# Key norms of a bidirectional recurrence: whole-tile products with a block matrix in place of compact sums and their spreading

### What is the reference?

```python
def heads(t):
    return t.reshape(2, B, L, H, N)          # 2 directions, L = 512, H = 8, N = 64

kk = heads(k * k_k)
kk = kk / jnp.maximum(jnp.sqrt(jnp.sum(kk * kk, axis=-1, keepdims=True)), 1e-12)
k = heads(k * (1.0 + (a - 1.0) * k_a))
...
sa = jnp.einsum('dbhvk,dbhk->dbhv', S, kk_t)
S = (S * w_t[..., None, :] - sa[..., :, None] * (kk_t * a_t)[..., None, :]
     + v_t[..., :, None] * k_t[..., None, :])
```

### What was edited?

`ssq` becomes one product of the 128x128 block matrix (ones where two channels share a head) with the tile of squares for each direction, 128x512 into banks 6 and 7, so that every channel already holds its head's sum. Clip (PSUM to SBUF), root and reciprocal then run on 128x512 for each direction in the tile `SQ`. The products `rn` go away; `kk` reads `SQ` from SBUF. `bon` takes over the wait for the tanh tiles that `rn` had.

```diff
--- before.py
+++ after.py
@@ -1457,10 +1457,10 @@
                     nc.vector.tensor_tensor(cx.oT[:, 4 + k, :], parts[k], y.u[:, k, :], ALU.mult)
 
 
-RW_PREP_ACT = "zr0 zr1 zv0 zv1 zk0 zk1 sq0 sq1 tw0 ta0 root tw1 ta1 af0 af1 lw0 lw1 ein0 en0 ein1 en1"
-RW_PREP_DVE = ("mr0 mr1 mv0 mv1 mk0 mk1 clip recip kk0 kk1 kd0 kd1 scan0 scan1 rk0 rk1 bv0 bv1 badd "
+RW_PREP_ACT = "zr0 zr1 zv0 zv1 zk0 zk1 sq0 sq1 tw0 ta0 root0 root1 tw1 ta1 af0 af1 lw0 lw1 ein0 en0 ein1 en1"
+RW_PREP_DVE = ("mr0 mr1 mv0 mv1 mk0 mk1 clip0 clip1 recip0 recip1 kk0 kk1 kd0 kd1 scan0 scan1 rk0 rk1 bv0 bv1 badd "
                "abx0 aby0 abx1 aby1 q20 q21 rs0 rs1 bb0 bb1 ks0 ks1")
-RW_PREP_PE = "w0 a0 ssq w1 a1 rn0 rn1 bon0 bon1"
+RW_PREP_PE = "w0 a0 ssq0 ssq1 w1 a1 bon0 bon1"
 RW_CHAIN = " ".join(f"s{j}q{q}" for j in range(NCH) for q in range(2))
 RW_SOLVE_PE = ("gb0 gx gb1 tr0 tr1 tr2 tr3 f1 tr4 tr5 tr6 tr7 x1 f2 gk0 gk1 x2 f3 x3 f4 x4 f5 x5 kv uw0 uw1 tq0 tq1 "
                "cc yc " + RW_CHAIN + " qs")
@@ -1501,7 +1501,6 @@
         K, V, BB = (both(n, [P, L]) for n in ("K", "V", "BB"))
         ABR = both("ABR", [P, TT, 2, P])
         AB, RS = ([ABR[q][:, :, e, :] for q in range(2)] for e in range(2))
-        rec = sb("rec", [P, 2, TT, 2])
         bonus = both("bonus", [P, L])
         pend = both("pend", [P, 2, NCH])
 
@@ -1625,37 +1624,23 @@
                     else:
                         pass
                 else:
-                    pe.wait_ge(pd.sem, pd.value("clip", m))
+                    pe.wait_ge(pd.sem, pd.value("clip1", m))
                 nc.tensor.matmul(ps[:, 6, :], wa_up[0:64, q, cols], low[0:64, q, :], start=True, stop=True)\
                     .then_inc(pp.sem, pp.one(f"w{q}", m))
                 if q == 0:
                     if m:
                         pe.wait_ge(sa.sem, sa.value("tr7", m - 1))
-                else:
-                    pe.wait_ge(pa.sem, pa.value("ta0", m))
                 nc.tensor.matmul(ps[:, 7, :], wa_up[64:128, q, cols], low[64:128, q, :], start=True, stop=True)\
                     .then_inc(pp.sem, pp.one(f"a{q}", m))
             if part == "ssq":
-                pe.wait_ge(pa.sem, max(pa.value("sq1", m), pa.value("tw0", m)))
                 for q in range(2):
-                    for t in range(TT):
-                        mm = nc.tensor.matmul(ps[:, 6, (q * TT + t) * 2:(q * TT + t) * 2 + 2], SQ[q][:, t * P:(t + 1) * P],
-                                              cx.blk64[:, 0:P:64], start=True, stop=True)
-                mm.then_inc(pp.sem, pp.one("ssq", m))
-            if part == "rn":
-                pe.wait_ge(pd.sem, pd.value("recip", m))
-                for q in range(2):
-                    bank = 7 - q
-                    pe.wait_ge(pa.sem, pa.value(("ta1", "tw1")[q], m))
-                    for t in range(TT):
-                        for h in range(2):
-                            wide = rec[:, q, t, h:h + 1].to_broadcast([P, 64])
-                            mm = nc.tensor.matmul(ps[64 * h:64 * h + 64, bank, t * P:(t + 1) * P], wide, cx.ident[:],
-                                                  start=True, stop=True)
-                    mm.then_inc(pp.sem, pp.one(f"rn{q}", m))
+                    pe.wait_ge(pa.sem, max(pa.value(f"sq{q}", m), pa.value(("tw0", "ta0")[q], m)))
+                    nc.tensor.matmul(ps[:, 6 + q, :], cx.blk64[:], SQ[q][:], start=True, stop=True)\
+                        .then_inc(pp.sem, pp.one(f"ssq{q}", m))
             if part == "bon":
                 for q in range(2):
                     pe.wait_ge(pd.sem, pd.value(f"rk{q}", m))
+                    pe.wait_ge(pa.sem, pa.value(("ta1", "tw1")[q], m))
                     if q and m >= 2:
                         pe.wait_ge(la.sem, la.value("affine", m - 2))
                     nc.tensor.matmul(ps[:, 7 - q, :], cx.blk64[:], SQ[q][:], start=True, stop=True)\
@@ -1804,8 +1789,6 @@
                             mm = nc.tensor.matmul(ps[r, A2[q], n * 64:n * 64 + 64], KA[q][r, n, :], Vt[q][r, t, h, :],
                                                   start=True, stop=True)
             mm.then_inc(sp_.sem, sp_.one("kv", m))
-            prep_tensor(pe, m + 1, "rn")
-
             pe.wait_ge(sd.sem, sd.value("in1", m))
             pe.wait_ge(sa.sem, sa.value("kv1", m))
             for q in range(2):
@@ -1924,8 +1907,9 @@
                     nc.scalar.activation(LW[q][:], LW[q][:], ACT.Identity, bias=cx.ones[:, 0:1])\
                         .then_inc(pa.sem, pa.one(f"lw{q}", m))
             if part == "root":
-                act.wait_ge(pd.sem, pd.value("clip", m))
-                nc.scalar.activation(rec[:], rec[:], ACT.Sqrt).then_inc(pa.sem, pa.one("root", m))
+                for q in range(2):
+                    act.wait_ge(pd.sem, pd.value(f"clip{q}", m))
+                    nc.scalar.activation(SQ[q][:], SQ[q][:], ACT.Sqrt).then_inc(pa.sem, pa.one(f"root{q}", m))
             if part == "exp":
                 for q in range(2):
                     act.wait_ge(pd.sem, pd.value(f"scan{q}", m))
@@ -2030,18 +2014,17 @@
                                                    in1=dst[q][:, b], op0=ALU.mult, op1=ALU.add)\
                         .then_inc(pd.sem, pd.one(f"{part}{q}", m))
             if part == "clip":
-                dve.wait_ge(pp.sem, pp.value("ssq", m))
-                if m:
-                    dve.wait_ge(pp.sem, pp.value("rn1", m - 1))
-                nc.vector.tensor_scalar(rec[:].rearrange("p q t h -> p (q t h)"), ps[:, 6, 0:16], 1e-24, None, ALU.max)\
-                    .then_inc(pd.sem, pd.one("clip", m))
+                for q in range(2):
+                    dve.wait_ge(pp.sem, pp.value(f"ssq{q}", m))
+                    nc.vector.tensor_scalar(SQ[q][:], ps[:, 6 + q, :], 1e-24, None, ALU.max).then_inc(pd.sem, pd.one(f"clip{q}", m))
             if part == "recip":
-                dve.wait_ge(pa.sem, pa.value("root", m))
-                nc.vector.reciprocal(rec[:], rec[:]).then_inc(pd.sem, pd.one("recip", m))
+                for q in range(2):
+                    dve.wait_ge(pa.sem, pa.value(f"root{q}", m))
+                    nc.vector.reciprocal(SQ[q][:], SQ[q][:]).then_inc(pd.sem, pd.one(f"recip{q}", m))
             if part == "kk":
                 for q in range(2):
-                    dve.wait_ge(pp.sem, pp.value(f"rn{q}", m))
-                    nc.vector.scalar_tensor_tensor(out=KK[q][:], in0=K[q][:], scalar=column(cx, "k_k", m), in1=ps[:, 7 - q, :],
+                    dve.wait_ge(pd.sem, pd.value(f"recip{q}", m))
+                    nc.vector.scalar_tensor_tensor(out=KK[q][:], in0=K[q][:], scalar=column(cx, "k_k", m), in1=SQ[q][:],
                                                    op0=ALU.mult, op1=ALU.mult).then_inc(pd.sem, pd.one(f"kk{q}", m))
                 for q in range(2):
                     dve.wait_ge(pa.sem, pa.value(f"af{q}", m))
@@ -2053,6 +2036,7 @@
                     nc.vector.tensor_tensor_scan(T1[q][:, v], fresh[:], LW[q][:, v], 0.0, ALU.mult, ALU.add)\
                         .then_inc(pd.sem, pd.one(f"scan{q}", m))
                 dve.wait_ge(pd.sem, pd.value("kd1", m))
+                dve.wait_ge(pd.sem, pd.value("kk1", m))
                 for q in range(2):
                     nc.vector.scalar_tensor_tensor(out=SQ[q][:], in0=R[q][:], scalar=half[:, 4, m:m + 1], in1=K[q][:],
                                                    op0=ALU.mult, op1=ALU.mult).then_inc(pd.sem, pd.one(f"rk{q}", m))
@@ -2241,7 +2225,7 @@
         with nc.Block() as block:
             @block.tensor
             def _(pe):
-                for part in ("wa0", "ssq", "wa1", "rn", "bon"):
+                for part in ("wa0", "ssq", "wa1", "bon"):
                     prep_tensor(pe, 0, part)
                 for m in range(HP):
                     solve_tensor(pe, m)
```

### What did one profiled run look like?

The page is one execution under the profiler, slowest core; times in us unless marked ns, Lnnn a source line. Parts: engine busy times, 40 slices in busy tenths (PEclk is TensorE's granted clock), DMA queues, the critical chain, the costliest instruction groups (busy, mean ns, idle before and its releaser), DMA issues. The chain is left out here.

```text
span 3310.1 us, 50960 instructions
## 1 busy us (share of the span) xinstructions
PE 3045.4 (92%) x21910; PEld 2363.7 (71%) x21910; DVE 1610.3 (49%) x2276; ACT 1294.7 (39%) x1991; POOL 118.4 (4%) x215
## 2 busy tenths in 40 slices
PE   7996787799999898999999988899999898989999
PEld 5753666677777776677777776577888775678887
DVE  5313665455354448745454448654333467553332
ACT  3213343243233433743233344555333336544241
POOL 0200000010000000010000010100000100000000
PEclk9997778799999999999999989999999999999999
DMA  4310000154553222254543221012332320032322
GB/s 140 102 51 17 4 4 4 66 162 131 176 155 122 73 89 83 72 157 139 178 140 134 81 89 53 1 46 84 101 98 93 97 80 1 1 99 93 102 91 88
DMA packets 224241, 289.10 MB, mean 87 GB/s; under 512 B 7968, under 2 KB 163912, under 8 KB 217873
## 3 DMA queue, kind: packets, MB, share of 16 engines
q1 hardware_dynamic: 213728, 226.26, 21.8%
q0 software_dynamic: 8704, 55.39, 4.9%
q10 hardware_dynamic: 1584, 4.19, 0.3%
HBM read 281.62 MB, written 2.10 MB: 86 GB/s over the span
## 5 line engine op out<-in xcount | busy, mean ns | idle before, releaser
L226 DVE TENSOR_TENSOR weights_low_all<-weights,weights_high_all 128x2048 fp32r<-128x2048 f32 x196 | 450.0, 2296 | 584.8 <-ACT weights_high_all L220 577.2
L220 ACT CAST weights_high_all<-weights 128x2048 fp32r<-128x2048 f32 x196 | 373.6, 1906 | 575.2 <-PE ps L234 573.1
L232 PE MATMUL ps<-ffn_h_high,weights_high_all 128*128 128x512 f32 x704 | 278.4, 395 | 0.9 <-DVE weights_low_all L226 0.9
L233 PE MATMUL ps<-ffn_h_low,weights_high_all 128*128 128x512 f32 x704 | 274.9, 390 | 0.0
L234 PE MATMUL ps<-ffn_h_high,weights_low_all 128*128 128x512 f32 x704 | 274.8, 390 | 0.0
L232 PE MATMUL ps<-mlp_h_high,weights_high_all 128*128 128x512 f32 x512 | 200.8, 392 | 3.5 <-DVE weights_low_all L226 1.8
L234 PE MATMUL ps<-mlp_h_high,weights_low_all 128*128 128x512 f32 x512 | 199.4, 389 | 0.0
L233 PE MATMUL ps<-mlp_h_low,weights_high_all 128*128 128x512 f32 x512 | 199.3, 389 | 0.0
L232 PE MATMUL ps<-weights_high_all,mlp_hid_high 128*128 128x512 f32 x512 | 199.2, 389 | 0.0
L233 PE MATMUL ps<-weights_low_all,mlp_hid_high 128*128 128x512 f32 x512 | 199.2, 389 | 0.0
L234 PE MATMUL ps<-weights_high_all,mlp_hid_low 128*128 128x512 f32 x512 | 199.2, 389 | 0.0
(11 more groups left out here) (549 smaller groups left out, 6232.6 us busy)
## 6 DMA issues: line engine op xcount, KB each, us to landing
mod_w<-in_w_mod POOLq DMA_DIRECT2D x48, 1024.0 KB, 5.1
weights<-in_ffn_w_up SPq DMA_DIRECT2D x88, 512.0 KB, 5.0
weights<-in_w_mlp_in SPq DMA_DIRECT2D x32, 1024.0 KB, 5.5
weights<-in_w_mlp_out SPq DMA_DIRECT2D x32, 1024.0 KB, 4.9
weights<-in_ffn_w_down SPq DMA_DIRECT2D x24, 768.0 KB, 4.5
weights<-in_mix_w_in SPq DMA_DIRECT2D x13, 1024.0 KB, 5.2
weights<-in_na_w_qkv SPq DMA_DIRECT2D x12, 1024.0 KB, 5.1
weights<-in_w_in SPq DMA_DIRECT2D x12, 1024.0 KB, 5.4
```

Of the source, the lines that this page charges most:

```text
L220: nc.scalar.copy(st.high[s][:], st.raw[s][:]).then_inc(st.high_done, 1)
L226: nc.vector.tensor_tensor(st.low[s][:], st.raw[s][:], st.high[s][:], ALU.subtract).then_inc(st.split_done, 1)
L232: nc.tensor.matmul(out, lh, rh, start=start, stop=False)
L233: nc.tensor.matmul(out, lh, rl, start=False, stop=False)
```

### How long did it take before?

| what | before |
|---|---|
| time, median of 3 runs (lowest to highest) | 3315.81 us (3313.59 to 3319.44) |
| profiled execution: its time, its span | 3311.89 us, 3310.1 us |
| busy, PE / DVE / ACT, share of the span | 92% / 49% / 39% |
| mean granted TensorE clock, share of full speed | 0.95 |
| first `clip` of the recurrence, last `clip` (starts) | 303.7 us, 514.9 us |
| stretch 321 to 386 us: PE, DVE, ACT busy; clock | 48.77, 39.90, 28.18 us; 0.76 |
| stretch 386 to 455 us: PE, DVE, ACT busy; clock | 54.69, 43.13, 27.39 us; 0.75 |

### What did the forecast say?

It took engines waiting in turn in the recurrence as the bound, set by when VectorE frees the `in` copies for `uw`. 3315.8 us plus about 4 us in three rounds, prologue near zero, gave about 3320 us, range 3312 to 3332.

### What happened to the run time?

About level: a run takes 0.21% more time than it did.

| | before | after |
|---|---|---|
| time, median of 20 runs | 3313.46 us | 3321.78 us |
| ratio after to before, 95% interval | | 1.0021 [1.0013, 1.003] |
| profiled execution: its time, its span | 3311.89 us, 3310.1 us | 3323.35 us, 3321.5 us |
| mean granted clock | 0.95 | 0.951 |

The kernel is slower by 0.21%, some 7 to 8 us. One execution of the changed kernel, at 6129.28 us, is left out of the ratio.

A forecast was written before the change was run, and what follows sets the result against it.

The forecast's parts named there:

- The late `in` copies: Woven rounds: reciprocals ahead of VectorE's `in` copies start `uw` 1.3 us later per round, about 4 us in three.
- The chain of roots, reciprocals, normalisation and copies: VectorE, woven round: first root at about 519.7 us, reciprocals end 526.4, normalisation 527.3, `in` copies 528.2 us.
- The strongest way to a slower kernel: TensorE idles some 4.5 us ahead of `uw`, clock halves, `uw` doubles: +11 us, 3331 us; slower overall 0.42.
- The sums of squares (`ssq`) gain nothing: TensorE: two whole products at clock 0.50 take about 3.8 us, against 3.57 us for 16 two-column loads.
- the way to a faster kernel: TensorE: dense `ssq` raises the clock earlier, `uw` starts no later: about 3313 us; faster overall 0.07.
- The prologue is near zero: In the prologue the reciprocals take the place of waiting for `rn`: change near zero.

### Why was the prediction right, and which term was not?

The main cause of the 0.2% loss is TensorE's clock. The change removes the spreading products `rn` (line 1653 of the kernel before) that stood between the products `kv` (line 1804) and `uw` (line 1817), and puts 6.56 us of reciprocals ahead of VectorE's `in` copies (line 2206) that release `uw`. TensorE then stands idle 4.3 to 5.6 us in each of the three woven rounds (two traces), its granted clock falls from 1.00 to 0.50, and the `uw` products take 18.55 and 18.77 us in three rounds in place of 11.15 us. Two runs show it as cause: with four products that nobody reads in that gap, and everything else as in the change, the kernel took 3312.07 us against 3318.36 us for the changed kernel and 3311.54 us for the kernel before on the same chip; with six, `uw` took 11.15 us again and the ratio to the kernel before was 0.9996 [0.9987, 1.0005].

The Trainium skill ("TensorE: Matmul & The Clock Gate", section "HAM oscillation — how this bites in real kernels") tells of a kernel whose matmul bursts start at half clock again and again, because the waits between them let the gate fall back; its waits are for DMA. This trace agrees, with a wait for VectorE: 0.50 at the start of `uw` in each of the three woven rounds.

- *About 3320 us, 3312 to 3332, most likely within 0.2%.* The measured 3321.78 us lies close to the point, and the ratio, 1.0021 [1.0013, 1.003], on the edge of the 0.2%. But that the point lies so close is luck: the sum had its weight on the late start of `uw`, 4 us, which came to 0.8 us, and left the fall of the clock, 7.4 us, to a rival.
- *The late `in` copies delay `uw` by 1.3 us per round, 4 us in all.* This term was mis-sized: `uw` started 0.8 us later in three rounds (0.5 us earlier in the first, 0.5 and 0.8 us later in the others), counted from the end of ScalarE's fourth copy of a round's inverse, the x copy (line 1979; 30.09 against 29.28 us). The chain of roots, reciprocals, normalisation and copies was sized well: the copies ended 10.24 us behind the x copy in the last woven round, where the forecast amounts to 10.6 us (it had them end at 528.2 us, with the x copy 0.3 us later than its 517.3 us in the kernel before). The late start was compared with one round of the kernel before only and charged three times, though the first round has no normalisation of an earlier one and stood at 9.97 us, not 9.53. That reciprocals at this place need not cost anything that the time shows was seen by adding them to the kernel before: ratio 0.9999 [0.999, 1.0007].
- *The strongest way to a slower kernel: the clock falls ahead of `uw`, 11 us more, 3331 us.* This happened, and was given as the less likely case where it was nearly the whole effect. Its size was 7.4 us, not 11: the forecast doubled all 3.60 us of `uw`, but the clock came back to 1.00 before `uw` ended, so that a round lost 2.0 to 2.9 us in the two traces.
- *The sums of squares (`ssq`) gain nothing, about 3.8 us at a clock of 0.50.* Right: 3.78 us in the last woven round, 3.43 and 3.27 us in the others. That the clock rises earlier behind the dense products was named only as the way to a faster kernel, about 3313 us. It did rise: the next low-rank products (line 1629 of the kernel before, second direction) took 0.69 and 0.59 us in all three woven rounds where they had taken 1.22 and 1.06 us. But it bought nothing on the path: `uw` waited for the `in` copies, 10.24 us behind the x copy in the last woven round, and the `kv` copies ended there at 8.47 us, against 8.45 us before.
- *The prologue is near zero.* It was +0.8 and +1.2 us in the two traces (31.49 us before, 32.32 and 32.67 us after, from the first square to the first mask).

With the reciprocals on 16 columns (norms not inverted) the kernel took 3306.68 us, 0.16% less than before. In its trace `uw` follows the `kv` copies at once and starts 3.6 us earlier in three woven rounds than in the kernel before, but takes 3.3 us longer, because the clock falls there too; the prologue is 2.4 us shorter. Which of these the time owes its gain to is not shown. One thing stays open: the last round, whose code is the same, took 72.51 us before (from first mask to the last output) and 74.90 and 74.18 us after, and 74.13 us with the gap filled by six products. Its `uw` accounts for 1.6 and 2.1 us of the two after: 5.31 and 5.79 us, starting at a clock of 0.50, against 3.71 us before and in the runs with filled gaps. No run isolates why.

### What carries over to other kernels?

Products that look like waste can be holding TensorE's clock: before taking them out, ask what TensorE does in that time instead, and price the stretch behind at half the clock for as long as the traces show that it lasts; here it added 2.0 to 2.9 us to 3.71 us. Work added on a side engine cost nothing that could be measured here as long as TensorE had something to do up to the moment it was released; the same work cost when it opened an idle stretch. Where a change lengthens a wait, compare the length of the unchanged products behind it, not only their start.

### What did the runs show of the hardware that was not expected?

In the run with four whole-tile products in the gap, the clock was 1.00 through the gap and fell to a mean of 0.70 and 0.67 in the two halves of the `uw` products (line 1817 of the kernel before) that followed a wait of 1.99 us. In the kernel before, waits of 1.16 to 1.76 us, followed by 1.97 us of the spreading products, left it at 1.00 through `uw`. So a gap much shorter than the 4.3 to 5.6 us of the changed kernel can still be followed by a fall. Nor does the length of the wait alone decide: with the reciprocals on 16 columns and no products in the gap, the clock was 1.00 through waits of 3.33, 3.50 and 3.83 us, and fell in the `uw` behind the first and the last, but not behind the one of 3.50 us.

In the changed kernel the clock rose behind the two whole-tile sums of squares: 0.50 while they ran (519.7 to 523.5 us), 0.78 and then 1.00 in the two stretches after. In the kernel before, whose compact sums stood there, it was still 0.56 from 518 to 521 us, behind the fourth x copy, and 1.00 only from 521 us on.
